# Expert weights in pairs of slabs: gate and down as 2 MB transfers

**Profiler page.** How to read it: one execution, slowest core, us unless ns; L and a number is a source line. 1 busy time by engine, 2 the same in 40 slices (tenths; PEclk the granted TensorE clock), 3 DMA queues, 4 the chain that set the end, 5 groups by cost and what they waited for, 6 DMA issues and landing times.

```text
span 1339.8 us, 17931 instructions
## 1 busy us (share of the span) xinstructions
PE 1246.9 (93%) x6097; PEld 1019.8 (76%) x6097; DVE 866.5 (65%) x986; ACT 704.1 (53%) x818; POOL 201.2 (15%) x242
## 2 busy tenths in 40 slices
PE   6999999999999999999968999999999999999990
PEld 6878777788787878787836888878777777777770
DVE  5445445486434444465546999878888888888863
ACT  4444334344323332142325877777777777777843
POOL 3200000000110001012240121212111111111114
PEclk9999999999999999999978999999999999999995
DMA  9250212265636464646355999999999999999947
GB/s 324 95 196 36 72 59 98 95 232 188 221 100 205 153 220 126 236 143 237 123 226 204 356 368 392 364 367 358 364 374 363 361 358 357 362 360 360 367 133 260
DMA packets 85359, 328.78 MB, mean 245 GB/s; under 512 B 13465, under 2 KB 14649, under 8 KB 60704
## 3 DMA queue, kind: packets, MB, share of 16 engines
q1 hardware_dynamic: 69536, 299.47, 60.2%
q0 software_dynamic: 15456, 28.21, 8.4%
q10 hardware_dynamic: 288, 0.07, 0.0%
HBM read 286.52 MB, written 57.95 MB: 257 GB/s over the span
## 4 chain that ended last, share of the span: by engine, by line
PE 43%; issue 3%; DMA 2%; DVEq 1%; DVE 1%; POOL 1%; ACT 1%; POOLq 0%; SPq 0%; ACTq 0%
PE pA L446 13%; PE pA L448 13%; PE pA L447 13%; PE pX L1760 2%; PE p L1775 1%; DMA acc_d<-xgt 1%; DMA raw<-acc_d 1%; DVEq L1297 0%; POOL hrstd L695 0%; DMA xgt<-h_d,xgt 0%; PE p L1701 0%; DVEq L1308 0%; DMA table_d<-xgt 0%; POOL rstd L693 0%; DVE xgt L1369 0%
## 5 line engine op out<-in xcount | busy, mean ns | idle before, releaser
L446 PE MATMUL pA<-whi,sth 128*128 128x512 f32 (+1 forms) x1152 | 466.8, 405 | 35.9 <-issue 26.1
L448 PE MATMUL pA<-whi,stl 128*128 128x512 f32 (+1 forms) x1152 | 446.1, 387 | 0.0
L447 PE MATMUL pA<-wlo,sth 128*128 128x512 f32 (+1 forms) x1152 | 444.1, 385 | 0.0
L434 DVE TENSOR_TENSOR wlo<-raw,whi 128x2048 fp32r<-128x2048 f32 x120 | 273.2, 2288 | 43.9 <-ACT whi L427 32.9
L446 PEld LDWEIGHTS pA<-whi,sth 128*128 128x128 f32 x1152 | 218.4, 190 | 90.3 <-issue 48.2
L427 ACT ACTIVATE whi<-raw 128x2048 fp32r<-128x2048 f32 x120 | 229.2, 1917 | 48.1 <-DMA raw<-in_expert_w_down_dram 27.9
L447 PEld LDWEIGHTS pA<-wlo,sth 128*128 128x128 f32 x1152 | 218.4, 190 | 44.5 <-issue 5.7
L448 PEld LDWEIGHTS pA<-whi,stl 128*128 128x128 f32 x1152 | 217.7, 189 | 45.3
L434 DVE TENSOR_TENSOR wlo<-arena,whi 128x2048 fp32r<-128x2048 f32 x95 | 216.9, 2288 | 53.2 <-ACT whi L427 51.3
L427 ACT ACTIVATE whi<-arena 128x2048 fp32r<-128x2048 f32 x95 | 182.4, 1922 | 63.9 <-DMA arena<-in_expert_w_up_dram 45.2
L860 ACT ACTIVATE sth<-xgt 128x512 fp32r<-128x512 f32 (+1 forms) x96 | 60.3, 631 | 185.6 <-PE pA L448 163.2
(11 more groups left out here) (200 smaller groups left out, 1196.2 us busy)
## 6 DMA issues: line engine op xcount, KB each, us to landing
arena<-in_expert_w_gate_dram SPq DMA_DIRECT2D x62, 1024.0 KB, 14.1
raw<-in_expert_w_down_dram SPq DMA_DIRECT2D x62, 1024.0 KB, 14.3
raw<-in_expert_w_up_dram SPq DMA_DIRECT2D x33, 1024.0 KB, 13.8
arena<-in_expert_w_up_dram SPq DMA_DIRECT2D x31, 1024.0 KB, 14.1
raw<-in_w_in_dram SPq DMA_DIRECT2D x15, 1024.0 KB, 8.8
arena<-in_x_dram SPq DMA_DIRECT2D x8, 512.0 KB, 3.7
z_d<-arena SPq DMA_DIRECT2D x8, 512.0 KB, 2.7
arena<-z_d SPq DMA_DIRECT2D x8, 512.0 KB, 3.8
```

Source lines behind the costliest of these rows:

```text
L434: nc.vector.tensor_sub(wlo[:, base % SPLIT_SLOTS, :], raw_slots[slot], whi[:, base % SPLIT_SLOTS, :].bitcast(F32)).then_inc(lo_conv, 1)
L446: nc.tensor.matmul(out_ap, hi[:, k, :], wh, start=first, stop=False)
L447: nc.tensor.matmul(out_ap, hi[:, k, :], wl, start=False, stop=False)
L448: return nc.tensor.matmul(out_ap, lo[:, k, :], wh, start=False, stop=last)
```

**Timings so far.**

| what | value |
|---|---|
| time, median of 3 | 1343.49 us |
| profiled execution: its own time | 1341.62 us |
| its span, first to last instruction | 1339.8 us |
| busy share of the span, PE / DVE / ACT | 93% / 65% / 53% |
| share of 16 DMA engines, queue q1 | 60.2% |
| weight slab, issue to landing, median | 13.8 to 14.3 us |
| conversion of a slab, ACT `whi` / DVE `wlo` | about 1.92 / 2.29 us |
| PE idle at the start of an expert, two that are 12 experts apart | at 1015.63 and 1243.39 us |

**Computes.**

```python
hid = jax.nn.silu(lax.ragged_dot(xs, w_gate, sizes)) * lax.ragged_dot(xs, w_up, sizes)   # 1024 -> 512, 32 experts
ys = lax.ragged_dot(hid, w_down, sizes) * ws[:, None]                                    # 512 -> 1024
out = jnp.zeros_like(t).at[tok].add(ys)
```

**Change tried.** From expert 3 on, the two gate slabs of an expert come as one 2 MB transfer into slots 3 and 4 (`arena`), and the two down slabs as another into slots 1 and 2 (`raw`). Such a transfer waits until both slots are free, and both conversions wait for the whole transfer, on a semaphore of its own. The up slabs, the first experts and the last two down slabs are loaded singly as before.

```diff
+PAIRS_FROM = 3
...
+        def slab_landed(eng, base, times):
+
+            slot, uses, _ = raw_slot(base, times)
+            e, j = (base - SLAB_X + 2) // 6, (base - SLAB_X + 2) % 6
+            if PAIRS_FROM <= e < NE and j not in (2, 3):
+                wait(eng, gate_in if j < 2 else down_in, 16 * (e - PAIRS_FROM + 1))
+            elif e >= NE and 1 <= slot <= 4:
+                wait(eng, raw_in[slot], (uses - (NE - PAIRS_FROM)) * 16)
+            else:
+                wait(eng, raw_in[slot], uses * 16)
+
         def split_hi(act, base, times=0):
-            slot, uses, _ = raw_slot(base, times)
-            wait(act, raw_in[slot], uses * 16)
+            slot = raw_slot(base, times)[0]
+            slab_landed(act, base, times)
...
-            for e in range(3, NE):
-                expert_load(e, range(6))
+            def load_pair(w, e, n, dst, done):
+
+                wait(sp, hi_conv, n - 4)
+                wait(sp, lo_conv, n - 4)
+                sp.dma_start(dst, w[0, e:e + 1].rearrange("a (h p k) n -> p (a h) (k n)", h=2, p=P)).then_inc(done, 16)
+
+            for e in range(PAIRS_FROM, NE):
+                load_pair(expert_w_gate, e, expert_slab(e, 0),
+                          arena[:, 0:2 * SLAB].rearrange("p (h n) -> p h n", h=2), gate_in)
+                expert_load(e, (2, 3))
+                load_pair(expert_w_down, e - 1, expert_slab(e, 4), raw[:, 1:3, :], down_in)
             expert_load(NE, (4, 5))
```

More of the change, by code:

```diff
@@ L362, in build @@
             "rows_done", "over_listed"))
-        y_half = sem("y_half")
+        y_half, gate_in, down_in = sem("y_half"), sem("gate_in"), sem("down_in")
         table_clear, ranks_read, router_set = sem("table_clear"), sem("ranks_read"), sem("router_set")
@@ L429, in split_lo @@
         def split_lo(dve, base, times=0):
-            slot, uses, _ = raw_slot(base, times)
-            wait(dve, raw_in[slot], uses * 16)
+            slot = raw_slot(base, times)[0]
+            slab_landed(dve, base, times)
             wait(dve, slab_free, base + times * 6 - SPLIT_SLOTS + 1)
```

**Forecast.** The prediction took the weight stream to set the expert stage's pace, with DMA engines 98 to 99% busy. From 1343.5 us it took 9 us for fewer boundaries and added 1 us of lag: 1335.5 us, range 1326 to 1346.

**Outcome.** New time over old: 1.0035, so close to no change.

The kernel with pairs took 1349.02 us (median of 8 runs, 1344.98 to 1350.86) against 1343.80 us for the kernel before (8 runs): ratio 1.0035, 95% interval 1.0024 to 1.0047. It is slower by about 5 us, where 8 us less was forecast.

What follows compares the result with a forecast made beforehand.

Steps and rivals of the forecast that it cites:

- A boundary between transfers costs 0.26 us, and the change removes two per expert: Expert stage's weight stream: rate dips once per 1 MB slab lose 0.26 us; two of six boundaries gone save 0.5 us.
- the term of 9 us in the sum: Expert stage: gain over 29 experts, counting only 0.3 us of the 0.5 us by which each expert's stream shortens.
- The gain was counted for 29 experts: Expert stage: the shorter stream was taken to save time at all 29 experts, 15 us in full, 9 us as counted.
- The idle time: PE in the expert stage: idle about 1.2 us per expert, about 18 us in all, letting nearly all the gain through.
- A late first slab is paid once, at the end, with 1 us: A pair's first slab is usable 3 us later; its burst delays DVE's token split some 1 us, paid once.
- The DMA engines don't run dry: Load queue: issue to landing is 14 us, mostly queueing; at least 5 us stay queued although slots stay empty longer.
- The rival, that the burst of conversions is paid by TensorE at every expert, 0.6 us each: At most of 29 experts PE pays DVE's burst, about 0.6 us each: 1361 us; chance of slower 0.20.

**Why the prediction was wrong.**

The change cost 5 us (1349.02 against 1343.80 us) where 8 us less was forecast. The main cause of the 5 us is the schedule that a pair imposes on a ring of only six slots: neither slab is converted before both have landed, and no slot is refilled before both are converted. With this schedule and the old 1 MB transfers the kernel took 1347.74 us, 1.0038 times the time before, against 1.0035 for the change itself.

- **A boundary between transfers costs 0.26 us, and the change removes two per expert.** This is the step that failed, and with it the term of 9 us in the sum. It read the dips of the DMA rate, one about every 3 us, as the price of ending a 1 MB transfer, because their spacing was that of the slabs. With pairs the dips stayed, and the late experts took 18.89 us each in both traces. In the run with the joint schedule but single 1 MB transfers, four or more boundaries passed within 12 us at a mean of 414 GB/s. Two boundaries fewer per expert, on the same schedule, gave 1.0035 instead of 1.0038 of the time before. The gain was not measurable, and by the intervals less than 3 us, not 9. The Trainium skill's page "DMA: Bandwidth & Descriptors", section "Anatomy of one DMA — SWDGE (gpsimd) path", calls the write of the semaphore "essentially free" on trn2. That section of the Trainium skill describes DMAs that GpSimd issues; this run, with loads that SyncE issues, agrees in that no price of ending a transfer shows.

- **The gain was counted for 29 experts.** From 760 to 850 us TensorE was busy for 89.77 of 90 us in the kernel before, so a shorter stream could have saved next to nothing there directly; only the late experts, with about 5% idle, had anything to give. The idle time itself was also read a little high: 1.2 us per expert, where the trace gives 17 us over 18 experts from 900 to 1240 us, or 0.9 us. The sum does not use that figure.

- **The packet time of q1, the queue of the weight loads, seemed to support a price per boundary.** It fell from 87.0% to 84.5% of the stretch from 903 to 1243 us, and one can divide that by the missing packets and find 0.2 us for each. But it fell as far, to 84.3%, in the run with the joint schedule and 1 MB transfers, with nearly all packets there (15490 against 15525; the change has 14939). So the fall is not the price of the missing packets.

- **A late first slab is paid once, at the end, with 1 us.** The place and the size were wrong. The tail took the same time: from the last expert's token cast to the end it was 63.1 us before (1339.8 - 1276.67) and 63.5 us after (1347.8 - 1284.26). The lag is paid in the first experts. There the ring is full, and TensorE sets the pace with 17.73 us per expert against 18.89 later; what is loaded ahead is what TensorE lives on. In the kernel before, the first conversion that waits for a load comes at 840 us, with pairs at 767 us. By expert 16, 5.5 us were lost, and at expert 31 the kernel was still 5.5 us behind.

- **The DMA engines don't run dry.** In the late stretch this nearly held: the busy share went from 0.99 to 0.97, and the rate from 362 to 360 GB/s. In the early stretch it did not: 349 against 368 GB/s from 760 to 800 us, and 368 against 385 from 800 to 850. The forecast had looked only from 900 us on, after the kernel before had used up its lead.

- **The rival, that the burst of conversions is paid by TensorE at every expert, 0.6 us each.** This went the right way, but the cost was 5 us and not 17, and not the same at every expert. Pairs from the twelfth expert on cost 1.0009 (0.9996 to 1.0022), about 0.06 us for each of 20 experts; pairs at experts 3 to 11 alone cost 1.0021 (1.0012 to 1.0031), about 0.31 us each. That the burst is what costs is not shown.

Splitting the schedule did not single out a half. With only the joint issue (both loads wait until both slots are free) the ratio was 1.0010 (1.0000 to 1.0020), with only the joint conversion (neither slab is converted before both have landed) 1.0008 (0.9994 to 1.0021). In its one trace each half alone catches up after expert 16, while the two together do not; whether that is more than the spread between traces, and why, stays open. So does why the stream keeps TensorE's pace at 385 GB/s from 800 to 850 us in the kernel before, and not afterwards at 361. What makes the dips stays open too: no run took away the scatter and the gather of GpSimd, whose DMAs share the engines.

**What to carry to other kernels.**

Joining two loads makes two slots of the ring into one: ask how much later a slot is refilled (here the first down load follows the second up load after 7 us instead of 2 to 3) and not only how many transfers are saved. Read a stage from its start, because a kernel that waits for its loads later may first be running on a lead. What was lost of the lead here was not won back while the pairs went on. A regular dip in a rate is not a cost of the event that has the same period, until a kernel with as many events and without the dips, or the reverse, has been seen.

**What the runs showed of the hardware.**

With several 1 MB transfers in flight, queue q1 and the indirect DMAs together reach 414 GB/s over 12 us, with 437 GB/s or more in about half of its slices. Making the two transfers of a pair into one, on the same schedule, gave 1.0035 against 1.0038 of the time before, a difference that these runs don't resolve. The Trainium skill's page "SBUF — State Buffer", section "The DMA setup-cost knee", gives about 2 us of fixed cost per transfer and advises joining transfers as far as possible when they are the limit. As an estimate from that page, two transfers fewer per expert would be worth up to 4 us each time; here, where the next transfer is already queued, no such gain shows, and the measurement decides.

In the kernels before and after, with 4.6 and 3.7 slabs in flight, the rate from 900 to 1240 us is 362 and 360 GB/s and the period 18.89 us, although the rate within an expert is distributed quite differently. In these traces the stream lost about one slab of depth without a loss of rate that stands out of the spread (18.66 to 18.90 us per expert over all seven traces).
